# Layer 1's attention with the queries on the partitions: maxima and sums from the full scores, exponentials transposed on TensorE, values in two products

## The chip, the cores and the metric

One core of one Trainium2 chip runs the kernel. The metric is the device time of one execution in microseconds (us). TensorE (PE) multiplies and writes PSUM, VectorE (DVE), ScalarE (ACT) and GpSimd (POOL) compute, SyncE (SP) issues transfers. Each engine takes its instructions in the order written; semaphores tie the engines together.

## The reference

A two-layer backbone in float32 over 1024 latent tokens and 256 context tokens, width 1024. Layer 0 has a pooling mixer beside differential attention, layer 1 has latent attention with 16 heads, and each layer ends in a SwiGLU network. The change is in layer 1's attention alone, whose core is

```python
MLA_HEADS, MLA_QK, MLA_V = 16, 96, 64
def attn_core(q, k, v, scale):
    s = jnp.einsum('bqhd,bkhd->bhqk', q.astype(F32), k.astype(F32)) * scale
    p = jax.nn.softmax(s, axis=-1)
    return jnp.einsum('bhqk,bkhe->bqhe', p, v.astype(F32)).astype(v.dtype)
```

for each head with q of 1024 x 96, k of 1280 x 96 (1024 latents, 256 context tokens) and v of 1280 x 64. The output (64 features of each head, for 1024 queries) goes, transposed, to the product with `w_out`.

## The kernel before

Products run in a rounded float32 form (fp32r). To keep float32's accuracy each operand is split into a high part (rounded) and a low part (the rest), and a product is made of three: high x high, high x low, low x high (`products`, L158 to L166). Every such matmul is recorded at L164.

`attention1` (L1184) walks 16 heads, each in `KS` = 10 steps of 128 keys. Keys lie on the partitions:

- `scores` (L1337): for 128 keys and 2 x 512 queries three products each, with 97 rows: the 97th row adds the query's negative maximum. They fill two pairs of PSUM banks in turn.
- ACT takes the exponential of each 128x512 block twice from PSUM, once rounded into `ph` (L1490) and once in full into `p` (L1491). POOL makes the low part `pl` = `p` - `ph` (L1546).
- `value` (L1339): three products of 512 queries for 128 keys: values' high part and a block of ones with `ph`, values' low part with `ph`, and high part and ones with `pl` (L1347 to L1349). The ones give the sums on 64 further rows. Both halves accumulate in banks 4 and 5 over the ten steps.
- The maximum must be known before the scores, so `aux` works one head ahead in banks 6 and 7: the high parts' scores with queries on the partitions (L1316, L1321), maxima on DVE (L1392, L1394), and a turn of the negative maxima into a row (L1312, L1387).
- Each head's keys and queries are loaded into one `stage` buffer from DRAM (`load_stage`, L1178, two DMAs), and split into parts by DVE (L1432 to L1445) and ACT (L1506, L1511). Values are loaded and split too (L1515, L1424).
- The output is copied by ACT (L1520), the sums go by DMA to columns, are inverted on DVE (L1450) and come back by DMA as rows, DVE multiplies (L1461), and ACT and DVE split the result into `oh` and `ol` (L1524, L1466).

At the end of the stage POOL splits the first three blocks of `w_out` (`split_block`, L131), then the next stage, `mixer_ffn`, starts.

Layer 0's attention (`attention0`, L175) already has queries on the partitions: one exponential over 1280 columns with its sum (L413), transposes with the identity as moving operand (L341), a copy of the turned block by ACT (L423), and maxima over 1024 columns (L465).

Of the kernel before, what the change touches and what calls it, by code (L numbers as in the profile page):

```python
# [10 lines left out]
F32 = mybir.dt.float32  # L11
# [8 lines left out]
T = LAT + CTX  # L20
# [1163 lines left out]
def attention1(e, oh, ol, residual, mixp, w_out, ring_at):  # L1184


    nc, S = e.nc, e.scratch
    with ExitStack() as ctx:
# [15 lines left out]
        AUX = MAXES + 2
# [7 lines left out]
        def whole_values(par):  # L1212
            return vs[:, par, :, 2 * VD1:3 * VD1].bitcast(F32)
# [4 lines left out]
        def low_values(par):  # L1218
            return vs[:, par, :, 2 * VD1:3 * VD1]

        def whole_queries(a, b):
            return e.stage[0:QK1, T + a:T + b]

        def unit(u):


            return (u // 2, u % 2) if u < 16 else (2 * (u - 16), 2)

        def walk(eng, step):


            def head(h, par, tiles, more=True):
                for kk in range(KS):
                    step(h, par, tiles, kk, more)
            head(0, 0, (0, None))
            with each(eng, HEADS1 // 2 - 1) as i:
                head(i * 2 + 1, 1, (i, i))
                head(i * 2 + 2, 0, (i + 1, i))
            head(HEADS1 - 1, 1, (HEADS1 // 2 - 1,) * 2, False)

        with nc.Block() as block:
            @block.sync
            def _(sp):
                free_at_start(sp, [(s["auxr"], 2), (s["exp"], 8), (s["pv"], 2), (s["raw"], 1),
                                   (s["whole"], 1), (s["ohi"], 1), (s["out"], 1), (s["neg"], 1)])
                sp.sem_inc(s["begun"], 1)

                def keys_and_queries(h):
                    sp.wait_ge(s["qklo"], h * 2)
                    load_stage(e, sp, h)  # L1250

                def values(h, par, first=False):
                    if not first:
                        sp.wait_ge(s["pv"], h * KS - KS + 2)
                    sp.dma_start(whole_values(par), S["v1"][:, :, bass.ds(h * VD1, VD1)].rearrange("t p v -> p t v")).then_inc(s[f"v{par}"], 16)

                def reciprocals(g):

                    sp.wait_ge(s["raw"], g + 2)
                    sp.dma_start(sums[:, :], raw[64:65, :].rearrange("o (p x) -> o p x", p=128)).then_inc(s["sums"], 16)  # L1260
# [2375 lines left out]
```

## Time and profile before

| | before |
|---|---|
| median of 3 runs | 3268.74 us (3265.78 to 3274.6) |
| span of the profiled execution | 3271.7 us |
| PE busy | 3100.0 us, 95% |
| DVE / ACT / POOL busy | 1864.1 / 1003.9 / 1887.5 us |
| layer 1's attention | from 1896.7 to 2484.1 us |

The profiled execution's time from outside is not shown apart; its span lies within the range of the runs, 3.0 us above their median. "Busy" is the time in which an engine has at least one instruction in flight. For PE the matmuls overlap, so a group's count times its duration is more than it costs: what a matmul costs is the distance to the next start. A queue's order matters as much as its sum: an instruction waits for everything written ahead of it on its engine.

### The profile page before, as it was taken

What the parts mean: (1) busy time and instruction counts of PE and PEld (TensorE: products, weight loads), DVE (VectorE), ACT (ScalarE), POOL (GpSimd) and SP (SyncE); (2) the same over time, 40 slices, a digit from 0 to 9 for tenths busy, and PEclk for the clock granted to TensorE, in tenths of its full rate; (3) what the DMA queues carried; (4) which work ended last, traced back from release to release, by engine and by line L of the source; (5) the groups of instructions that cost most, each with busy time, mean ns of one, the idle gap of its engine ahead of it and who ended that gap; (6) DMA issues with size and microseconds to landing.
All of it is one profiled execution on the core that took longest, in us unless ns stands there. A gap on an engine that the chain in (4) does not pass through costs nothing. (4 is left out here: it accounts for less than half of the span.)

```text
span 3271.7 us, 43749 instructions
## 1 busy us (share of the span) xinstructions
PE 3100.0 (95%) x14814; PEld 2549.7 (78%) x14814; DVE 1864.1 (57%) x2502; ACT 1003.9 (31%) x1761; POOL 1887.5 (58%) x1700
## 2 busy tenths in 40 slices
PE   7998998999999999999898979999998999999999
PEld 6777876788888888888786757777776778888887
DVE  5585665555444444444535557777766765454454
ACT  4323675140000000000333447676672311010110
POOL 3584775652222222222433258888888688888884
PEclk9999998999999999999999989999999999999999
DMA  6367223322122121211122441111114111111112
GB/s 234 111 201 202 69 57 120 123 71 67 63 64 64 64 64 58 63 59 59 51 80 98 144 137 40 47 40 39 47 29 146 61 45 58 45 51 58 52 47 81
DMA packets 123537, 262.52 MB, mean 80 GB/s; under 512 B 35184, under 2 KB 66160, under 8 KB 123312
## 3 DMA queue, kind: packets, MB, share of 16 engines
q1 hardware_dynamic: 110256, 217.76, 21.2%
q10 hardware_dynamic: 13184, 43.52, 4.4%
q8 instruction: 54, 0.88, 0.1%
q14 instruction: 43, 0.35, 0.0%
HBM read 217.60 MB, written 43.58 MB: 80 GB/s over the span
## 5 line engine op out<-in xcount | busy, mean ns | idle before, releaser
L1546 POOL TENSOR_TENSOR a_pl<-a_p,a_ph 128x512 fp32r<-128x512 f32 x320 | 450.7, 1430 | 103.4 <-ACT a_p L1491 98.4
L2483 DVE SCALAR_TENSOR_TENSOR residual<-ps,mod,residual 128x512 f32<-128x512 f32 (+1 forms) x440 | 302.8, 696 | 312.0 <-PE ps L164 312.0
L128 POOL TENSOR_TENSOR small<-ident 128x1 f32<-128x1 f32 x108 | 41.6, 385 | 704.0 <-PE ps L164 407.3
L164 PE MATMUL ps<-mixed_hi,l_whi 128*128 128x512 f32 (+1 forms) x1200 | 426.4, 355 | 6.0 <-PE ps L164 4.0
L164 PE MATMUL ps<-mixed_lo,l_whi 128*128 128x512 f32 (+1 forms) x1200 | 425.5, 355 | 0.0
L164 PE MATMUL ps<-mixed_hi,l_wlo 128*128 128x512 f32 (+1 forms) x1200 | 425.2, 354 | 0.0
L164 PE MATMUL ps<-hidden,l_whi 128*128 128x512 f32 (+1 forms) x1056 | 284.2, 357 | 6.3 <-POOL l_wlo L139 5.1
L164 PE MATMUL ps<-a_q,a_k 97*128 97x512 f32 x960 | 273.2, 398 | 1.2 <-POOL a_q L1565 1.2
L164 PEld LDWEIGHTS ps<-mixed_hi,l_whi 128*128 128x128 f32 x1200 | 227.3, 189 | 40.0 <-issue 8.1
L164 PEld LDWEIGHTS ps<-mixed_lo,l_whi 128*128 128x128 f32 x1200 | 227.4, 189 | 31.5
L164 PEld LDWEIGHTS ps<-mixed_hi,l_wlo 128*128 128x128 f32 x1200 | 227.1, 189 | 31.7
L1490 ACT ACTIVATE a_ph<-ps 128x512 fp32r<-128x512 f32 x320 | 192.4, 601 | 179.9 <-PE ps L164 179.0
L139 POOL TENSOR_TENSOR l_wlo<-l_raw,l_whi 128x1024 fp32r<-128x1024 f32 x88 | 230.6, 2620 | 7.3
L164 PE MATMUL ps<-hidden,whi 128*128 128x512 f32 x704 | 221.0, 396 | 6.5 <-POOL wlo L1849 3.5
L1392 DVE TENSOR_REDUCE a_top<-ps 128x1 f32<-128x512 f32 x256 | 172.3, 687 | 95.6 <-PE ps L1316 95.6
L164 PEld LDWEIGHTS ps<-hidden,l_whi 128*128 128x128 f32 x1056 | 188.2, 190 | 35.4 <-POOL l_wlo L139 5.2
L2255 ACT ACTIVATE hidden<-gated 128x512 fp32r<-128x512 f32 (+1 forms) x70 | 39.5, 565 | 564.2 <-DVE gated L2472 564.1
L164 PEld LDWEIGHTS ps<-a_q,a_k 97*128 97x128 f32 x960 | 179.9, 191 | 38.3 <-issue 1.4
L1849 POOL TENSOR_TENSOR wlo<-raw,whi 128x512 fp32r<-128x512 f32 x144 | 187.2, 1300 | 12.0
L1491 ACT ACTIVATE a_p<-ps 128x512 f32<-128x512 f32 x320 | 193.2, 604 | 0.0
L164 PE MATMUL ps<-hidden,l_wlo 128*128 128x512 f32 (+1 forms) x528 | 187.7, 356 | 0.0
L2472 DVE TENSOR_TENSOR gated<-gated,ps 128x512 f32<-128x512 f32 (+1 forms) x70 | 42.1, 604 | 217.2 <-PE ps L164 208.4
(355 smaller groups left out, 7413.6 us busy)
## 6 DMA issues: line engine op xcount, KB each, us to landing
l_raw<-in_w_ffn SPq DMA_DIRECT2D x66, 512.0 KB, 3.6
raw<-in_w_ffn SPq DMA_DIRECT2D x66, 512.0 KB, 3.7
l_vraw<-in_mod_t ACTq DMA_DIRECT2D x48, 512.0 KB, 3.7
f_vraw<-in_mod_t ACTq DMA_DIRECT2D x24, 512.0 KB, 4.1
a_k<-scratch_k SPq DMA_DIRECT2D x32, 320.0 KB, 7.0
f_raw<-in_w_in SPq DMA_DIRECT2D x16, 512.0 KB, 5.2
l_raw<-in_w_out SPq DMA_DIRECT2D x16, 512.0 KB, 3.8
raw<-in_w_out SPq DMA_DIRECT2D x16, 512.0 KB, 4.5
```

The source lines that it names most:

```text
L128: e.nc.gpsimd.tensor_tensor(e.spare[:, 0:1], e.ident[:, 0:1], e.ident[:, 0:1], ALU.mult)
L139: nc.gpsimd.tensor_tensor(e.wlo[:, s, 0:n], e.raw[:, s, 0:n], e.whi[:, s, 0:n].bitcast(F32), ALU.subtract).then_inc(e.split_done, 1)
L164: last = nc.tensor.matmul(out, a, b, start=at == 0, stop=at == n - 1)
L1392: nc.vector.tensor_reduce(top[:, q:q + 1, c], e.ps[:, bank:bank + BANK], AX.X, ALU.max).then_inc(s["auxr"], 1)
L1490: nc.scalar.activation(ph[:, kk % 2, c], b, ACT.Exp).then_inc(s["exp"], 1)
L1491: nc.scalar.activation(p[:, kk % 2, c], b, ACT.Exp).then_inc(s["exp"], 1)
L1546: nc.gpsimd.tensor_tensor(pl[:, kk % 2, c], p[:, kk % 2, c], ph[:, kk % 2, c].bitcast(F32), ALU.subtract).then_inc(s["pl"], 1)
L1849: nc.gpsimd.tensor_tensor(wl[:, slot(pos), :], of, wh[:, slot(pos), :].bitcast(F32), ALU.subtract).then_inc(s["half"], 1)
L2255: nc.scalar.activation(hh[:, y, a:a + w], hm[:, a:a + w], ACT.Copy).then_inc(s["hi"], 1)
L2472: nc.vector.tensor_tensor(hm[:, a:a + w], sg[:, a:a + w], e.ps[:, 3 * BANK + a:3 * BANK + a + w], ALU.mult).then_inc(s["prod"], 1)
L2483: last = nc.vector.scalar_tensor_tensor(h[:, m, a:a + w], e.ps[:, o:o + w], e.mod[:, g, c:c + 1], h[:, m, a:a + w], ALU.mult, ALU.add)
```

## The change

It rewrites `attention1`. Work now goes in 32 half heads H (head H // 2, 512 queries), each with `KS` = 10 steps of 128 keys; a query tile n has 128 queries, four per half.

- Scores have queries on the partitions: a tile's 1280 scores (1024 latents in two groups, 256 context keys) fill 2.5 PSUM banks; the two tiles in flight share the middle bank for the context. They are made one half ahead, or two (tile 0), one group per step as `GROUPS` lists.
- DVE takes the maximum of the whole scores (`top`), ACT one exponential over 1280 columns with the maximum as bias and the sum as second output (`exps`). They are taken at steps 0, 2, 5 and 7 (`TAKEN`). `aux`, the 97th row and the ones are gone.
- `turn` transposes the four tiles' exponentials for 128 keys into one bank (two banks in turn); ACT copies them rounded (`high`), DVE makes the low part from PSUM (`low`).
- `value` has two products: high and low parts of the values lie side by side as 128 columns and give 64 rows each; ACT copies one set of rows, DVE the other (`copy_out`), POOL adds them, multiplies by the inverse sums (`output`) and makes the low part (`output_low`).
- Keys, queries and values are split on POOL. Sums are inverted as columns, written to DRAM as a row (`row`) and read back spread (`spread`).
- The loops are written out (no `Fori`).

The diff, cut to its core:

```diff
-        UNITS = {0: range(0, 3), 1: range(3, 5), 2: range(5, 8), 3: range(8, 11), 4: range(11, 14), 5: range(14, 16), 6: range(16, 18),
-                 7: range(18, 20), 8: range(20, 22)}
+        SB, TB, OB = (0, LAT + CTX), 5 * BANK, 7 * BANK
+        LATENT_AT, CONTEXT_AT = (0, CTX), (LAT, 0)
+        GROUPS = (("l", 1, 1, 0), ("l", 1, 1, 1), ("l", 1, 2, 0), ("l", 1, 2, 1), ("c", 1, 2, 0), ("l", 1, 3, 0), ("l", 1, 3, 1),
+                  ("l", 2, 0, 0), ("l", 2, 0, 1), ("c", 2, 0, 0))
+        TAKEN = {0: (1, 0), 2: (1, 1), 5: (1, 2), 7: (1, 3)}
...
+            @block.tensor
+                def arrived(n):
+                    h, q = divmod(n, 8)
+                    if q == 0:
+                        pe.wait_ge(s["klo"], h + 1)
+                        pe.wait_ge(s["qlo"], h + 2 if h else 1)
+                def latent(n, x):
+                    if x == 0:
+                        arrived(n)
+                        if n >= 2:
+                            pe.wait_ge(s["exp"], n - 1)
+                    last = product(n, x * BANK, BANK, SB[n % 2] + LATENT_AT[n % 2] + x * BANK)
+                def context(n):
+                    if n:
+                        pe.wait_ge(s["exp"], n)
+                    for x in (n, n + 1):
+                        last = product(x, LAT, CTX, SB[x % 2] + CONTEXT_AT[x % 2])
+                def turn(j):
+                    H, kk = divmod(j, KS)
+                    if kk == 0:
+                        pe.wait_ge(s["exp"], 4 * H + 4)
+                    if j >= 2:
+                        pe.wait_ge(s["pl"], j - 1)
+                    for y in range(4):
+                        n = 4 * H + y
+                        a, o = key_column(n, kk), TB + j % 2 * BANK + y * 128
+                        last = nc.tensor.transpose(e.ps[:, o:o + 128], P[:, n % 8, a:a + 128], e.ident[:])
+                def value(j):
+                    H, kk = divmod(j, KS)
+                    if kk == 0:
+                        if H % 2 == 0:
+                            pe.wait_ge(s["vlo"], H // 2 + 1)
+                        if H:
+                            pe.wait_ge(s["oa"], H)
+                            pe.wait_ge(s["ob"], H)
+                    pe.wait_ge(s["pl"], j + 1)
+                    both = vs[:, H // 2 % 2, kk, :]
+                    nc.tensor.matmul(e.ps[:, OB:OB + BANK], both, ph[:, j % SLOTS, :], start=kk == 0, stop=False)
+                    nc.tensor.matmul(e.ps[:, OB:OB + BANK], both, pl[:, j % SLOTS, :], start=False, stop=kk == KS - 1).then_inc(s["pv"], 1)
...
+                turn(0)
+                for j in range(STEPS):
+                    H, kk = divmod(j, KS)
+                    if j + 1 < STEPS:
+                        turn(j + 1)
+                    kind, ahead, y, x = GROUPS[kk]
+                    if H + ahead <= LAST:
+                        scores(kind, 4 * (H + ahead) + y, x)
+                    if j:
+                        value(j - 1)
...
+            @block.vector
+                def top(n):
+                    dve.wait_ge(s["lat"], n + 1)
+                    dve.wait_ge(s["ctx"], n // 2 + 1)
+                    if n % 2:
+                        dve.wait_ge(s["exp"], n)
+                    nc.vector.tensor_reduce(neg[:, n % 4:n % 4 + 1], e.ps[:, SB[n % 2]:SB[n % 2] + T], AX.X, ALU.max, negate=True)\
+                      .then_inc(s["neg"], 1)
+                for j in range(STEPS):
+                    H, kk = divmod(j, KS)
+                    if taken(j) is not None:
+                        top(taken(j))
+                    if j + 1 < STEPS:
+                        low(j + 1)
+                    if kk == 0 and H:
+                        copy_out(H - 1)
+                    if kk == 8 and H < LAST:
+                        recip(H + 1)
...
+            @block.scalar
+                for j in range(STEPS):
+                    H, kk = divmod(j, KS)
+                    if j + 1 < STEPS:
+                        high(j + 1)
+                    if kk == 0 and H:
+                        copy_out(H - 1)
+                    if taken(j) is not None:
+                        exps(taken(j))
+                    if kk == 5 and H:
+                        out_high(H - 1)
...
+            @block.gpsimd
+                for H in range(1, LAST):
+                    h = H // 2
+                    if H % 2:
+                        pool.wait_ge(s["vlo"], h + 2)
+                        if h + 2 < HEADS1:
+                            keys_high(h + 2)
+                            pool.wait_ge(s["khi"], h + 3)
+                        output(H - 1)
+                        pool.wait_ge(s["whole"], H)
+                        if h + 2 < HEADS1:
+                            keys_low(h + 2)
+                            pool.wait_ge(s["klo"], h + 3)
+                        output_low(H - 1)
+                        pool.wait_ge(s["olo"], H)
+                        if h + 2 < HEADS1:
+                            queries_high(h + 2)
+                    else:
+                        if h + 1 < HEADS1:
+                            pool.wait_ge(s["qhi"], h + 2)
+                        output(H - 1)
+                        output_low(H - 1)
+                        pool.wait_ge(s["olo"], H)
+                        if h + 1 < HEADS1:
+                            queries_low(h + 1)
+                            pool.wait_ge(s["qlo"], h + 3)
+                            values(h + 1)
```

## Rows read from the trace of the kernel before

**Rows 1.** The page, part 1: busy us of each engine, share, instructions

```profile
PE 3100.0 (95%) x14814; PEld 2549.7 (78%) x14814; DVE 1864.1 (57%) x2502; ACT 1003.9 (31%) x1761; POOL 1887.5 (58%) x1700
```

**Rows 2.** Busy time in stretches: length, busy by engine (instructions), PE clock, DMA share, GB/s

```profile
1896.70:1918.40 21.70, 16.98 (x41) 11.20 (x41) 13.62 (x23) 6.24 (x10) 17.93 (x13) 0.50 0.30 69
1918.40:2465.00 546.60, 534.35 (x2377) 410.95 (x2376) 386.56 (x464) 379.06 (x708) 445.25 (x317) 0.99 0.17 47
2465.00:2484.10 19.10, 4.59 (x19) 2.65 (x17) 11.90 (x11) 5.00 (x7) 15.90 (x13) 0.76 0.24 83
```

**Rows 3.** Timeline, layer 1's attention: start us, us, engine, line, operation, count [idle before]

```profile
1904.59 4.27 DVE L1392 TENSOR_REDUCE a_top<-ps 128x1 f32<-128x512 f32 x7
...
2204.72 0.85 PE L164 MATMUL ps<-a_q,a_k 97*128 97x512 f32 x3
...
2205.64 0.40 PE L1347 MATMUL ps<-a_ph,a_v 128*128 128x512 f32 x1
...
2432.69 0.40 PE L1321 MATMUL ps<-a_k,a_q 96*128 96x256 f32 x2
```

**Rows 4.** Timeline of ACT: copies of two heads' outputs, one after the other

```profile
2061.48 1.02 ACT L1520 ACTIVATE a_raw<-ps 128x1024 f32<-128x1024 f32 x1
2096.10 1.02 ACT L1520 ACTIVATE a_raw<-ps 128x1024 f32<-128x1024 f32 x1
```

**Rows 5.** Timeline, layer 0's attention, whose operations the change uses

```profile
382.05 0.15 DVE L479 TENSOR_REDUCE a_negmax<-a_max 128x1 f32<-128x2 f32 x1
...
382.30 1.33 ACT L413 ACTIVATE a_p<-ps,a_negmax 128x1280 f32<-128x1280 f32 x1 [0.96 <-DVE a_negmax L479]
...
382.84 0.60 PE L341 MATMUL ps<-ident,a_p 128*128 128x128 f32 x4
...
383.27 1.89 PE L355 MATMUL ps<-a_pt,a_v 128*128 128x256 f32 x8
383.52 0.19 ACT L413 ACTIVATION_READ_ACCUMULATOR a_p<-ps,a_negmax 128x1 f32 x1
383.61 0.59 ACT L423 ACTIVATE a_pt<-ps 128x512 f32<-128x512 f32 x1
...
384.09 1.33 ACT L413 ACTIVATE squares<-ps,a_negmax 128x1280 f32<-128x1280 f32 x1
...
385.95 0.60 PE L341 MATMUL ps<-ident,a_p 128*128 128x128 f32 x4
...
386.58 0.60 ACT L423 ACTIVATE a_pt<-ps 128x512 f32<-128x512 f32 x1 [1.08 <-PE ps L341]
```

**Rows 6.** Groups of DVE by line and form: busy us, mean ns, idle before, releaser

```profile
L1392 DVE TENSOR_REDUCE a_top<-ps 128x1 f32<-128x512 f32 x256 | 172.3, 687 | 95.6 <-PE ps L1316 95.6
L465 DVE TENSOR_REDUCE a_max<-ps 128x1 f32<-128x1024 f32 x64 | 78.1, 1220 | 48.1 <-PE ps L316 48.1
...
L3270 DVE TENSOR_TENSOR f_ol<-ps,f_oh 128x512 fp32r<-128x512 f32 x20 | 13.5, 681 | 3.6 <-ACT f_oh L3114 3.6
```

**Rows 7.** Groups of POOL in the stretch from 1890 to 2480 us

```profile
L1546 POOL TENSOR_TENSOR a_pl<-a_p,a_ph 128x512 fp32r<-128x512 f32 x320 | 450.7, 1430 | 103.4 <-ACT a_p L1491 98.4
L139 POOL TENSOR_TENSOR wlo<-raw,whi 128x1024 fp32r<-128x1024 f32 x3 | 7.9, 2624 | 0.3
...
L137 POOL TENSOR_SCALAR whi<-raw 128x1024 fp32r<-128x1024 f32 x3 | 3.1, 1043 | 0.0
...
L1565 POOL TENSOR_TENSOR a_q<-stage,a_q 96x1024 fp32r<-96x1024 f32 x1 | 2.3, 2342 | 0.0
```

**Rows 8.** Timeline of PE: the first products behind two of its longer idle times

```profile
1749.90 0.47 PE L164 MATMUL ps<-h_wkh,hidden 128*128 128x512 f32 x1 [3.78 <-DVE h_qn L1107]
...
2643.80 0.72 PE L2054 MATMUL ps<-l_factor,whi 128*128 128x512 f32 x2 [3.21 <-POOL l_factor L1902]
```

**Rows 9.** Busy time in the stretch 2.1 us behind the first of them

```profile
1752.00:1755.00 3.00, 3.00 (x9) 2.34 (x8) 1.88 (x3) 0.64 (x2) 2.92 (x5) 0.57 0.25 92
```

**Rows 10.** DMA issues from 1890 to 2480 us: count, KB each, median us to landing

```profile
stage<-scratch_k SPq DMA_DIRECT2D x16, 480.0 KB, 4.3
```

More of the change, by code:

```diff
@@ new lines, in attention1 @@
+        ph, pl = at_above("a1_ph", [128, SLOTS, BANK], F32R), at_above("a1_pl", [128, SLOTS, BANK], F32R)
+        oa, ob, rec = (at_above("a1_" + x, [128, BANK], F32) for x in ("oa", "ob", "rec"))
+        neg, sums, cols = at_above("a1_neg", [128, 8], F32), at_above("a1_sums", [128, 8], F32), at_above("a1_cols", [128, 2, 4], F32)
+        assert above <= nc.sbuf_top
+        s = {x: sem("a1_" + x) for x in ("khi", "qhi", "first", "klo", "qlo", "vhi", "vlo", "v0", "v1", "lat", "ctx", "neg", "exp", "turn", "ph", "pl", "pv",
+                                         "oa", "ob", "sum", "whole", "ohi", "olo", "cols", "row", "rec", "x")}
@@ L1218, in low_values, with place, rows @@
         def low_values(par):
[L1219 to L1239, printed above, removed]
+            return vs[:, par, :, VD1:2 * VD1]
+        def place(buf, H):
+            h, c = divmod(H, 2)
+            return buf[64 * (h % 2):64 * (h % 2) + 64, h // 2, c * BANK:(c + 1) * BANK]
+        def rows(buf, H):
+            return buf[64 * (H // 2 % 2):64 * (H // 2 % 2) + 64, :]
         with nc.Block() as block:
@@ L1243, in _ @@
             def _(sp):
[L1244 to L1255, printed above, removed]
@@ L1281, in _ @@
-                reciprocals(HEADS1 - 2)
-                sp.wait_ge(s["st"], 2 * KS * HEADS1)
+                row(0)
+                for H in range(HALVES1):
+                    h = H // 2
+                    if H % 2 == 0 and 2 <= h + 1 < HEADS1:
+                        values(h + 1)
+                    spread(H)
+                    if H % 2 == 0 and h + 2 < HEADS1:
+                        stage(h + 2)
+                    if H < LAST:
+                        row(H + 1)
+                sp.wait_ge(s["lat"], TILES)
@@ L1464, in low @@
-                def low(g, par, tile):
-                    dve.wait_ge(s["ohi"], g + 2)
-                    nc.vector.tensor_tensor(place(ol, par, tile), whole[64 * par:64 * par + 64, :],
-                                            place(oh, par, tile).bitcast(F32), ALU.subtract).then_inc(s["out"], 1)
-                nc.vector.tensor_copy(ident[:], e.ident[:]).then_inc(s["unit"], 1)
-                for u in range(AUX):
-                    read_aux(0, 0, u, True)
-                walk(dve, step)
@@ new lines, in output_low @@
+                def output_low(H):
+                    pool.wait_ge(s["ohi"], H + 1)
+                    low(place(ol, H), rows(oa, H), place(oh, H), "olo")
+                for x, n in (*e.vstored, *e.stored):
+                    pool.wait_ge(x, n)
+                pool.wait_ge(e.stage_q, 16)
+                high(qs[0:QK1, 0, 0, BANK:LAT], whole_queries(BANK, LAT), "qhi")
+                pool.wait_ge(s["qhi"], 1)
+                pool.wait_ge(s["qlo"], 1)
+                low(qs[0:QK1, 0, 1, BANK:LAT], whole_queries(BANK, LAT), qs[0:QK1, 0, 0, BANK:LAT], "qlo")
```

439 lines of the change are left out of this document (179 added, 260 removed).

## The prediction

> **What bounds the kernel now.** I read the page first: PE is busy 95% of the span [rows 1]. Then the busy time of three stretches of layer 1's attention: start, heads, end, from 1896.7 us to the first matmul of the next stage at 2484.1 [rows 2]. In the middle stretch PE is busy 534.4 of 546.6 us at a granted clock of 0.99; POOL has 445, DVE 387, ACT 379. So PE bounds it by its own work. The timeline gives the price of that work: from 2204.72 to 2205.64 run four products of 512 columns, 0.23 us each; two of 256 columns take 0.40 with 0.28 for one, so they stand 0.12 apart [rows 3]. ScalarE's copy of each head's output comes every 34.62 us [rows 4]: that is the head's period.
>
> **PE's part of the change.** The maximum's products per head (16 of 512 columns, 8 of 256, and 8 of 128) go: 3.7 + 1.0 + some 0.7 us. Scores keep 30,720 columns but are cut 1024 + 256: 48 x 0.23 + 24 x 0.12 = 14.0 us, as 60 x 0.23 = 13.9 before. Values go from 60 to 40 products: 13.9 to 9.3 us. Turning the exponentials adds 80 transposes. Layer 0 has just these: four start 0.43 us before the next kind [rows 5], 0.108 each, 8.6 us. New sum 31.9 us per head, 15.9 per half head (512 queries, ten steps of 1.59: turn 0.43, score group 0.70, value 0.46). If PE still set the pace, heads would be 2.7 us shorter. The Trainium skill ("TensorE: Matmul & The Clock Gate", Part 4: PE-mode transpose) gives some 275 ns for one transpose inside a kernel; paid in full that would make a half head 22.6 us. The rows have that duration too (0.60 for four spaced 0.108, so 0.28 for one), but the spacing is what PE pays.
>
> **The other engines' parts.** Per half head DVE does 4 maxima over 1280 columns, 10 low parts from PSUM, one output copy; ACT does 4 exponentials over 1280, 10 high parts, 2 small copies. A maximum takes 0.687 us over 512 and 1.220 over 1024 [rows 6], so 1.49 over 1280 by that slope (bounds: 1.37, two of 512; 1.72, 2.5 times the 512 row); I take 1.49, near the 1024 row. A low part from PSUM takes 0.68; queued, it frees DVE after 0.61, as seven maxima of 0.687 took 4.27 [rows 3, 6]. ACT's exponential is followed by the next instruction after 1.31, and its sum is read at 1.41; copies follow after 0.48 and end at 0.59 [rows 5]. Sums of what they occupy: DVE 4 x 1.42 + 10 x 0.61 + 0.6 + 0.2 = 12.5 us, ACT 4 x 1.31 + 10 x 0.48 + 2 x 0.5 = 11.0, both under 15.9. So none is full; but now they pass each tile back and forth, in written order, and that has to be laid out.
>
> **The handoffs.** DVE to ACT costs 0.10 us (382.20 to 382.30); a turn's transposes to ACT 0.63 from their start (385.95 to 386.58) [rows 5]. For ACT to DVE and to PE I take 0.1 too. Bounds 0 and 0.2 for each.
>
> **One half head, from the start of its first PE step (0).** PE step j runs turn(j+1), a score group, value(j-1). Turn(j+1) needs low(j-1), since it takes its bank. ACT's order is high(j+1), then at steps 0, 2, 5, 7 an exponential; DVE's is the maximum (same steps), then low(j+1). A maximum of an odd tile also waits for the even tile's exponential, a tile's score group for the exponential two tiles back. With the queues as the half before leaves them (its last low part started 0.26 before 0):
> - Maximum 0 runs from 0.35 to 1.84, low(1) 1.77 to 2.45, DVE's output copy 2.38 to 3.07. PE's last value of the old half ends at 1.75; ACT copies it from 1.78 (free 2.26), and only then does exponential 0, free 3.57. Value(0) needs both copies: 3.18 in place of 2.72.
> - High(2) waits behind exponential 0 and ends 4.17, low(2) 4.27 to 4.88; maximum 1 is queued behind it and gives 6.37; exponential 1 6.47 to 7.78.
> - Low(3) waits behind maximum 1 (6.30 to 6.98), so turn(5) and step 4 start at 7.09; its context group needs exponential 1: 8.00. High(4) waits behind exponential 1 and ends 8.38, low(4) and low(5) to 9.70; maximum 2 gives 11.19; exponential 2 11.29 to 12.60.
> - The output's high part follows, 0.5, to 13.10; high(7) 13.70, low(7) to 14.41; maximum 3 gives 15.90; exponential 3 from 16.00, complete 17.42.
> - PE's steps so start at 0, 1.59, 3.64, 5.23, 7.09, 9.27, 10.86, 12.45, 14.59. In step 9 turn(10), the first of the next half, needs exponential 3: 17.53; that PE step ends at 19.14.
>
> The next half's first low part then stands 0.28 before its step, as assumed at the start, so the loop closes: **19.14 us, not 15.9**. PE's waits along it add up to the same: value(0) for DVE's output copy 0.46, step 4 0.75 (low(3), then exponential 1 for the shared context bank), step 5 0.09, step 8 0.55, step 9 1.35 (sum 3.2). Nine handoffs of 0 or 0.2 instead of 0.1 make it 18.2 or 20.0; three maxima of 1.37 or 1.72 lie on it too, -0.4 or +0.7.
>
> **A second wait, once per head.** `queries_low(h+1)` is now POOL's, in its even halves, behind `output(H-1)` and `output_low(H-1)`. But PE's step 7 of that very half starts head h+1's first scores: `arrived` asks for `qlo` at 12.88. POOL cannot have it: `output_low` waits for the output's high part, which ACT runs after exponential 2 and ends at 13.2. Then output_low, 64x512: 1.27 (between 1.17, half of 96x1024's 2.34, and the mean 1.43 of 128x512), and queries_low, 96x1024: 2.34 [rows 7]. PE resumes at 17.05. This stall of 4.2 us is in 14 halves (H = 2 to 28). PE would wait for exponential 3 until 17.53 anyway, so the stall replaces that wait and part of it is free. From 17.05 at full clock the rest of step 7 (1.16) and steps 8 and 9 (3.2) end at 21.4: +2.3.
>
> **The clock after that stall.** Where PE had idled 3.78 us the clock fell soon after it resumed, while an idle of 3.21 us was followed by two products in 0.72 us, full pace [rows 8]; the stretch behind the first has clock 0.57 and 9 products in 3 us [rows 9], 0.43 each. An idle of 4.2 us lies on the bad side. I let one such stretch of 3 us run at 1.2 GHz: half of it, 1.5 us, is lost (bounds 0 and 3). Such a half is then 22.9 us.
>
> **Hidden parts.** The stage's loads land 4.3 us after issue [rows 10]; keys for head h+2 are asked for at about 17 of an even half, so they are there at 21.5, before POOL turns to them, and are needed a head later. The row of sums (cols, row, spread) has a whole half head. POOL's sum is some 18 us of 42. If a load took 15 us more, these would surface; nothing near that is seen.
>
> **Start and end.** Start: keys' and queries' parts to about 1901, tile 0's scores at half clock 4 us, four tiles of maximum and exponential in series, 4 x 3.1, plus a context wait of 0.7: the first step at 1918.5, as late as now (bounds 5 us either way). Last two halves: H = 30 has no scores beyond step 6: 18.5. H = 31 has neither scores nor exponentials: ten steps at half of turn-high-low, (0.63 + 0.59 + 0.1 + 0.68 + 0.1)/2 = 1.06: 10.6. POOL has to end too: it splits three weight blocks after output_low(30), at 8.5 of H = 31; a block takes 1.04 + 2.62 [rows 7], so it ends at 19.5.
>
> **The sum.** 1918.5 + 16 x 19.14 (H = 0 and the odd ones to 29) + 14 x 22.9 + 18.5 + 19.5 + 0.5 for the next stage's start = 2583.8, against 2484.1: **+100 us**. What follows the stage is untouched. On the profiled span of 3271.7 that is 3371; the median of the runs is 3.0 lower: **3368 us**.
>
> **Rivals.**
> - The clock holds through the stall: 14 x 1.5 less, 3347. For it: an idle of 3.21 did no harm. Against: 3.78 did. 15%.
> - No stall at step 7, because ACT reaches the output's high part well ahead (it needs `whole`, ready near 6): 14 x 3.8 less, 3315. Against: ACT's written order puts it behind exponential 2. 12%.
> - The other side, faster: the loop closes under PE's work, because lows and maxima overlap more than I laid out; halves of 15.9: 1918.5 + 30 x 15.9 + 14 + 20 = 2430, 54 us less than 2484, so 3215. It decides once the mean half falls below 17.6 ((2484.1 - 1918.5 - 38.5) / 30). For it: DVE and ACT have 12.5 and 11.0 us of work. Against: the written order with maximum and exponential in series four times per half. 9%; another 3% for a time within the measurement.
> - More stalls than laid out: the clock low twice as long, or POOL's 2.34 and 1.27 stretched towards DVE's contended 1.43 mean: 14 x 2 to 3 us more, near 3403. 13%.
> - The forecast as summed: 48%.
>
> **Numbers.** Handoffs move 30 halves by 0.9 each, 27 us either way, maxima by -11 to +21. The range takes in the no-clock and the no-stall case and the worse one: 3312 to 3410. What a measurement can tell from no change is about 0.3%, 10 us: faster 9%, same 3%, slower 88%.
>
> **What would show it.** Right: ACT's output copies every 42 us per pair of halves, halves alternating near 19 and 23; PE busy near 32 of 42 us; a PE wait near 4 us on POOL's queries, 14 times, with the clock at 0.5 behind it; PE waits on ACT's exponential of about 1 us per half and on DVE's low parts; no DMA wait. The transposes' part of PE 0.108 each. Wrong: halves of equal length (no wait on the queries), PE busy above 90% in the stretch (the loop is hidden), or maxima over 1280 far from 1.49 us.

## The result, and the profile after

Before 3268.89 us, after 3387.47 us (medians of 4 runs each; the changed kernel's lie between 3386.27 and 3388.52). The ratio is 1.036, with a 95% interval of 1.0346 to 1.0375: slower by 118.6 us. The prediction was 3368 us in a range of 3312 to 3410. The profiled execution's span is 3386.4 us, against 3271.7.

Part 1 of the page, which answers to [rows 1]:

```profile
PE 3128.0 (92%) x15454; PEld 2579.8 (76%) x15454; DVE 1870.4 (55%) x2521; ACT 1008.4 (30%) x1680; POOL 1694.3 (50%) x1555
```

POOL lost 193 us of work (1887.5 to 1694.3), and DVE and ACT have as much as before. No engine's share has grown, and the kernel is slower: the loss lies in waits and in the clock. Busy time in three stretches of the new kernel (columns as in [rows 2]): the start of the stage, its half heads, its end:

```profile
1896.70:1921.00 24.30, 15.60 (x52) 11.77 (x53) 8.66 (x8) 8.23 (x10) 14.27 (x10) 0.64 0.75 237
1921.30:2586.00 664.70, 567.14 (x3018) 443.15 (x3017) 402.17 (x506) 384.91 (x630) 256.74 (x177) 0.94 0.18 39
2586.00:2601.10 15.10, 0.76 (x3) 0.35 (x3) 3.70 (x5) 1.22 (x2) 10.85 (x9) 0.61 0.31 116
```

The middle stretch grew from 546.6 to 664.7 us. PE is busy in 85% of it instead of 98%, at a mean clock of 0.94 instead of 0.99. DVE has work for 402 of 665 us and ACT for 385.

The groups that the change brought (page, part 5):

```profile
L164 PE MATMUL ps<-a_k,a_q 96*128 96x512 f32 (+1 forms) x1152 | 322.0, 401 | 78.7 <-issue 55.7
L1400 DVE TENSOR_TENSOR a_pl<-ps,a_ph 128x512 fp32r<-128x512 f32 x320 | 217.1, 687 | 264.4 <-ACT a_ph L1467 262.9
L1353 PE MATMUL ps<-ident,a_p 128*128 128x128 f32 x1280 | 206.1, 286 | 25.6 <-ACT a_p L1459 18.1
L1459 ACT ACTIVATE a_p<-ps,a_neg 128x1280 f32<-128x1280 f32 x128 | 170.0, 1328 | 135.0 <-DVE a_neg L1394 134.2
L1394 DVE TENSOR_REDUCE a_neg<-ps 128x1 f32<-128x1280 f32 x128 | 189.6, 1481 | 10.2 <-PE ps L164 7.0
```

The maximum over 1280 columns takes 1.481 us (1.49 was taken), the low part from PSUM 0.687 (0.68), the exponential 1.328.

The waits, stretch 1900 to 2600 us: who waited for whom, us in total, times, longest:

```profile
DVE a_pl L1400 <- ACT a_ph L1467: 262.9, 146, 4.7
...
ACT a_p L1459 <- DVE a_neg L1394: 134.2, 98, 6.8
...
PE ps L164 <- issue: 55.7, 14, 4.1
...
SPq L1279 <- DMA scratch_sum<-a_cols: 69.4, 27, 7.6
```

DVE waits for ACT while ACT waits for DVE: that is the loop of handoffs. The third row is the second wait of the forecast: 14 times, 55.7 us, 3.98 each. PE is at the first scores of head h+1 then (L164, step 7 of the even halves 2 to 28).

Here is one half head, H = 9, in rows picked from the timelines of ACT, DVE and PE (start, duration, engine; `...` marks rows left out). The first row is the copy of half 8's output, which comes in step 0 of H = 9. The last rows are ACT's copies of halves 9, 10 and 11, which answer to [rows 4]:

```profile
2112.46 0.60 ACT L1473 ACTIVATE a_oa<-ps 64x512 f32<-64x512 f32 x1 [0.57 <-PE ps L1367]
2113.08 1.33 ACT L1459 ACTIVATE a_p<-ps,a_neg 128x1280 f32<-128x1280 f32 x1
2114.40 1.08 ACT L1467 ACTIVATE a_ph<-ps 128x512 fp32r<-128x512 f32 x2
2115.02 0.69 DVE L1400 TENSOR_TENSOR a_pl<-ps,a_ph 128x512 fp32r<-128x512 f32 x1 [1.43 <-ACT a_ph L1467]
2115.63 1.48 DVE L1394 TENSOR_REDUCE a_neg<-ps 128x1 f32<-128x1280 f32 x1
2117.14 1.33 ACT L1459 ACTIVATE a_p<-ps,a_neg 128x1280 f32<-128x1280 f32 x1 [1.67 <-DVE a_neg L1394]
...
2121.80 1.33 ACT L1459 ACTIVATE a_p<-ps,a_neg 128x1280 f32<-128x1280 f32 x1 [0.68 <-DVE a_neg L1394]
...
2126.38 1.33 ACT L1459 ACTIVATE a_p<-ps,a_neg 128x1280 f32<-128x1280 f32 x1 [1.67 <-DVE a_neg L1394]
2127.85 0.66 PE L1353 MATMUL ps<-ident,a_p 128*128 128x128 f32 x4 [1.04 <-ACT a_p L1459]
...
2131.30 0.59 ACT L1473 ACTIVATE a_oa<-ps 64x512 f32<-64x512 f32 x1 [0.55 <-PE ps L1367]
...
2155.54 0.59 ACT L1473 ACTIVATE a_oa<-ps 64x512 f32<-64x512 f32 x1 [0.57 <-PE ps L1367]
...
2174.66 0.59 ACT L1473 ACTIVATE a_oa<-ps 64x512 f32<-64x512 f32 x1 [0.55 <-PE ps L1367]
```

Count from the first copy, which stood at 1.78 of the half in the forecast. Exponentials follow 0.62, 4.68, 9.34 and 13.92 us later; laid out were 0.48, 4.69, 9.51 and 14.22. Between 2113.08 and 2117.14 the loop can be seen: exponential, high part, low part (DVE waits 1.43), maximum (1.48), next exponential (ACT waits 1.67). Halves 9 and 11 last 18.84 and 19.12 us from copy to copy, the even half between them 24.24. In H = 9 PE is busy 17.1 of the 18.84 us.

The stall in that even half (H = 10), on the timeline, and the busy time around two such stalls, 3 us each behind the first stretch:

```profile
2142.66 1.26 POOL L1505 TENSOR_TENSOR o_lo<-a_oa,o_hi 64x512 fp32r<-64x512 f32 x1 [7.39 <-ACT o_hi L1477]
...
2144.00 2.34 POOL L1505 TENSOR_TENSOR a_q<-stage,a_q 96x1024 fp32r<-96x1024 f32 x1
...
2146.44 1.62 PE L164 MATMUL ps<-a_k,a_q 96*128 96x512 f32 x3 [3.92 <-issue]
```

```profile
2142.00:2146.50 4.50, 0.58 (x6) 0.38 (x4) 2.69 (x3) 2.83 (x6) 3.68 (x3) 0.92 0.05 17
2146.50:2149.50 3.00, 3.00 (x10) 2.41 (x10) 0.00 (x0) 0.14 (x2) 2.20 (x2) 0.50 0.71 195
2149.50:2152.50 3.00, 3.00 (x12) 2.41 (x10) 0.78 (x2) 0.60 (x1) 1.26 (x1) 0.50 0.54 100
2152.50:2155.50 3.00, 3.00 (x21) 2.60 (x20) 2.11 (x3) 1.20 (x2) 0.00 (x0) 0.99 0.00 0
...
2189.90:2192.90 3.00, 2.98 (x10) 2.40 (x11) 0.00 (x0) 0.36 (x2) 2.27 (x2) 0.54 0.68 181
2192.90:2195.90 3.00, 3.00 (x18) 2.61 (x18) 1.07 (x3) 1.19 (x2) 1.26 (x1) 0.90 0.54 114
```

POOL waits for ACT's `o_hi`, makes `o_lo` (1.26) and the queries' low part (2.34), and PE goes on 0.1 us later. Then PE runs at half clock (0.50, 1.2 GHz): for 6 us behind the first stall, for a little over 3 behind the second. This alternates through the stage: even halves last 24.25 and 23.09 us in turn, 23.67 on average. Odd halves last 18.84 and 19.14 in turn, 18.99 on average.

The end of the stage, timeline of SyncE, POOL and PE:

```profile
2574.57 0.36 SPq L1272 DMA_DIRECT2D scratch_sum<-a_cols  x1
2582.63 0.33 SPq L1279 DMA_DIRECT2D a_rec<-scratch_sum  x1
2582.82 1.28 POOL L1505 TENSOR_TENSOR o_lo<-a_oa,o_hi 64x512 fp32r<-64x512 f32 x1 [2.77 <-ACT o_hi L1477]
2583.06 2.25 SPq L122 DMA_DIRECT2D raw<-in_w_out  x3
2589.63 0.19 POOL L128 TENSOR_TENSOR small<-ident 128x1 f32<-128x1 f32 x1 [5.52 <-issue]
...
2601.08 0.76 PE L164 MATMUL ps<-o_hi,whi 128*128 128x512 f32 x1 [14.12 <-PEq L1254]
```

POOL is through with half head 30 at 2584.10 and then waits 5.52 us for the three blocks of `w_out`. SyncE asks for them at 2583.06 only, because it first sat at the read-back of the last sums, whose write had been issued at 2574.57.

### The profile page after: what moved, and what is told of

Same layout as the page of the kernel before. It is cut to its first block and busy times, and to the rows that moved or that the text cites. A ratio compares the mean times of both kernels' runs of the same rounds, so it can differ in the third digit from the quotient of the medians.

```text
span 3386.4 us, 43429 instructions
## 1 busy us (share of the span) xinstructions
PE 3128.0 (92%) x15454; PEld 2579.8 (76%) x15454; DVE 1870.4 (55%) x2521; ACT 1008.4 (30%) x1680; POOL 1694.3 (50%) x1555
## 5 line engine op out<-in xcount | busy, mean ns | idle before, releaser
L164 PE MATMUL ps<-mixed_hi,l_whi 128*128 128x512 f32 (+1 forms) x1200 | 426.4, 355 | 6.0 <-PE ps L164 4.0
L164 PE MATMUL ps<-mixed_lo,l_whi 128*128 128x512 f32 (+1 forms) x1200 | 425.4, 355 | 0.0
L164 PE MATMUL ps<-mixed_hi,l_wlo 128*128 128x512 f32 (+1 forms) x1200 | 425.2, 354 | 0.0
L164 PE MATMUL ps<-a_k,a_q 96*128 96x512 f32 (+1 forms) x1152 | 322.0, 401 | 78.7 <-issue 55.7
L1400 DVE TENSOR_TENSOR a_pl<-ps,a_ph 128x512 fp32r<-128x512 f32 x320 | 217.1, 687 | 264.4 <-ACT a_ph L1467 262.9
L164 PE MATMUL ps<-hidden,l_whi 128*128 128x512 f32 (+1 forms) x1056 | 284.1, 357 | 6.3 <-POOL l_wlo L139 5.1
L164 PEld LDWEIGHTS ps<-a_k,a_q 96*128 96x128 f32 x1152 | 188.8, 203 | 105.0 <-issue 58.7
L164 PEld LDWEIGHTS ps<-mixed_hi,l_whi 128*128 128x128 f32 x1200 | 227.3, 189 | 40.0 <-issue 8.1
L164 PEld LDWEIGHTS ps<-mixed_lo,l_whi 128*128 128x128 f32 x1200 | 227.4, 189 | 31.7
L164 PEld LDWEIGHTS ps<-mixed_hi,l_wlo 128*128 128x128 f32 x1200 | 227.1, 189 | 31.8
L1353 PEld LDWEIGHTS ps<-ident,a_p 128*128 128x128 f32 x1280 | 159.9, 147 | 93.8 <-DVE a_pl L1400 37.1
L1353 PE MATMUL ps<-ident,a_p 128*128 128x128 f32 x1280 | 206.1, 286 | 25.6 <-ACT a_p L1459 18.1
L164 PE MATMUL ps<-hidden,whi 128*128 128x512 f32 x704 | 219.2, 393 | 7.2 <-POOL wlo L1872 4.3
L1467 ACT ACTIVATE a_ph<-ps 128x512 fp32r<-128x512 f32 x320 | 182.4, 593 | 142.4 <-PE ps L1353 140.5
L164 PEld LDWEIGHTS ps<-hidden,l_whi 128*128 128x128 f32 x1056 | 188.2, 190 | 35.4 <-POOL l_wlo L139 5.2
L1459 ACT ACTIVATE a_p<-ps,a_neg 128x1280 f32<-128x1280 f32 x128 | 170.0, 1328 | 135.0 <-DVE a_neg L1394 134.2
L1394 DVE TENSOR_REDUCE a_neg<-ps 128x1 f32<-128x1280 f32 x128 | 189.6, 1481 | 10.2 <-PE ps L164 7.0
```

What stands on the lines that cost most here:

```text
L164: last = nc.tensor.matmul(out, a, b, start=at == 0, stop=at == n - 1)
L1353: last = nc.tensor.transpose(e.ps[:, o:o + 128], P[:, n % 8, a:a + 128], e.ident[:])
L1394: nc.vector.tensor_reduce(neg[:, n % 4:n % 4 + 1], e.ps[:, SB[n % 2]:SB[n % 2] + T], AX.X, ALU.max, negate=True)\
L1400: nc.vector.tensor_tensor(pl[:, j % SLOTS, :], e.ps[:, o:o + BANK], ph[:, j % SLOTS, :].bitcast(F32), ALU.subtract)\
L1459: nc.scalar.activation(P[:, n % 8, :], e.ps[:, SB[n % 2]:SB[n % 2] + T], ACT.Exp, bias=neg[:, n % 4:n % 4 + 1], accum_out=sums[:, n % 8:n ...
L1467: nc.scalar.activation(ph[:, j % SLOTS, :], e.ps[:, o:o + BANK], ACT.Copy).then_inc(s["ph"], 1)
```

## The experiments

Times are medians; each ratio is to the kernel before, run on the same chip, with its 95% interval. That kernel's own median was 3268.9 us beside the change, 3265.3 beside the first four experiments, 3269.4 beside the next three and 3269.1 beside the last, so differences in us across these groups are good to some 4 us. The halves are distances between ACT's output copies.

### The queries' low part first

```diff
                     else:
                         if h + 1 < HEADS1:
-                            pool.wait_ge(s["qhi"], h + 2)
+                            queries_low(h + 1)
+                            pool.wait_ge(s["qlo"], h + 3)
                         output(H - 1)
                         output_low(H - 1)
                         pool.wait_ge(s["olo"], H)
                         if h + 1 < HEADS1:
-                            queries_low(h + 1)
-                            pool.wait_ge(s["qlo"], h + 3)
                             values(h + 1)
```

> The changed kernel with one POOL step moved: in even halves the low part of the next head's queries is made first, before the output's sum, product and low part. Theory (the queries' low part stands behind ACT's high part of the output, PE idles some 4 us for it and comes back at half clock): even halves fall from 23.7 us on average to the odd ones' 19.0, 14 x 4.7 = 66 us less than 3387: 3322, PE clock 1.0 in all heads. Rival (the even halves are long for another reason, such as the values' or the stage's loads, or the clock falls by itself): 3387, halves still alternate.

Measured: 3323.08 us, ratio 1.0175 (1.0158 to 1.0192), 64 us less than the change. All halves from H = 1 to 30 last 18.83 to 19.14 us, even ones too. Busy time of one stretch in the changed kernel, then of the same one in this:

```profile
1921.30:2440.00 518.70, 444.59 (x2364) 348.64 (x2363) 314.31 (x394) 299.57 (x491) 204.32 (x140) 0.94 0.19 41
```

```profile
1921.30:2440.00 518.70, 468.96 (x2624) 363.71 (x2624) 348.00 (x437) 331.51 (x545) 231.28 (x159) 1.00 0.21 47
```

The clock is 1.00 and 2624 products fit where 2364 did. So 14 stalls cost 64.4 us, 4.6 each, by POOL's order alone; the even halves themselves say 23.67 - 18.98 = 4.7. The rest of the loss, 58 us against the 3265.3 of the kernel before, is not this wait.

### Filling the stall

In the same halves PE repeats the transposes of step 8 (six times in all, into the same bank) just ahead of the wait for the queries; POOL's order is that of the change.

```diff
-                    for y in range(4):
+                    again = 5 if kk == 8 and H % 2 == 0 and 2 <= H < LAST - 1 else 0
+                    for y in [*range(4)] * (1 + again):
```

> The changed kernel with its POOL order as it is, and useless work added for PE: in the 14 even halves with the stall, the four transposes of step 8 are issued six times over instead of once (the same data to the same place, some 2 us), just before PE waits for the queries. The wait ends when it did, only the idle time is cut from about 4 to about 2 us. Theory (half of what the even halves lose is the clock that falls in the idle time): even halves 21.4 us instead of 23.7, 14 x 2.2 = 31 us less: 3356, and the clock stays near 1.0 behind the wait. Rival (the clock falls for another reason, or idle time of 2 us is enough): no gain, 3387 or a little more.

Measured: 3360.99 us, ratio 1.0296 (1.0278 to 1.0313): 26.5 us less, with 280 transposes more. The half H = 10 runs some 8 us earlier here than in the change. The first product behind its stall, and the busy time in the stall and behind it:

```profile
2138.62 0.94 PE L164 MATMUL ps<-a_k,a_q 96*128 96x512 f32 x3 [1.74 <-issue]
```

```profile
2134.10:2138.60 4.50, 2.78 (x25) 2.55 (x24) 2.78 (x3) 2.81 (x6) 3.62 (x2) 1.00 0.05 16
2138.60:2141.60 3.00, 2.98 (x16) 2.48 (x17) 0.48 (x1) 0.82 (x3) 2.29 (x2) 1.00 0.69 188
```

PE is busy 2.78 of 4.50 us instead of 0.58, its idle time shrinks from 3.9 to 1.74 us, and the clock stays at 1.00. Ten of the 14 even halves last 21.36 to 21.51 us, the 21.4 of the forecast at full clock. The other four still last near 23.1, and over them the clock is 0.93 instead of 1.00 (0.52 from 2098 to 2101 us, behind the stall of H = 8), although PE idled no longer there: 1.74 to 1.90 us in all 14. Why the clock fell in these four is open. So the stall itself costs 21.4 - 19.0 = 2.4 us, and the low clock behind it 23.67 - 21.4 = 2.3, against the 1.5 that were taken.

### Each maximum twice

From here on all kernels have the queries first. Each maximum is taken twice, once into a column that nobody reads.

```diff
+                    nc.vector.tensor_reduce(twice[:, n % 4:n % 4 + 1], e.ps[:, SB[n % 2]:SB[n % 2] + T], AX.X, ALU.max, negate=True)
                     nc.vector.tensor_reduce(neg[:, n % 4:n % 4 + 1], e.ps[:, SB[n % 2]:SB[n % 2] + T], AX.X, ALU.max, negate=True)\
                       .then_inc(s["neg"], 1)
```

> As e1_queries_first, and DVE takes each tile's maximum twice, the first time into a column nobody reads. DVE's work grows from some 12.5 to 18.2 us per half head, still under the 19.0 that a half takes. Theory (maximum, exponential, high and low part follow one another in the written order; three maxima lie on the chain that closes a half): halves grow by at least 3 x 1.4, 5 us with the fourth half hidden: 24 us, 31 halves and the start: 3322 + 160 = 3482. Rival (a half is set by PE's or by an engine's sum, DVE has 6 us to spare): 3322, no change.

Measured: 3492.16 us, ratio 1.0695 (1.0673 to 1.0716), 169 us more than the first experiment. Group of the added maxima, and the busy time:

```profile
L1395 DVE TENSOR_REDUCE a_twice<-ps 128x1 f32<-128x1280 f32 x128 | 189.6, 1482 | 10.9 <-PE ps L164 7.7
```

```profile
1921.30:2440.00 518.70, 389.22 (x2042) 293.17 (x2042) 390.51 (x426) 258.64 (x424) 176.41 (x121) 0.96 0.17 37
```

In the first experiment DVE was idle for a third of the stretch (348 of 519 us busy), and yet 128 x 1.48 = 190 us of added work cost 169. The maximum lies on the loop. Thirty halves last 24.05 us on average instead of 18.98, the 24 of the expectation, which is 152 us of the 169. The first output copy comes 14.7 us later (1957.91 against 1943.26), where the expectation's 160 us leave some 10 for the start and H = 0. Of these 14.7, the start's four maxima in series are 5.9, and its first product is 1.2 later. Over six halves the clock is 0.93, over the others 1.00, which adds some 4 us; what brings it down here no run isolates.

### One value product in place of two

This kernel leaves out the product with the exponentials' low part `pl`, so its output lacks that part.

```diff
-                    nc.tensor.matmul(e.ps[:, OB:OB + BANK], both, ph[:, j % SLOTS, :], start=kk == 0, stop=False)
-                    nc.tensor.matmul(e.ps[:, OB:OB + BANK], both, pl[:, j % SLOTS, :], start=False, stop=kk == KS - 1).then_inc(s["pv"], 1)
+                    nc.tensor.matmul(e.ps[:, OB:OB + BANK], both, ph[:, j % SLOTS, :], start=kk == 0, stop=kk == KS - 1).then_inc(s["pv"], 1)
```

> As e1_queries_first, and the values have one product per step instead of two: the low part of the exponentials is left out of the sum (it is still made). PE's work falls by 10 x 0.23 = 2.3 us per half. Theory (PE isn't the bound of a half, only the few PE steps on the chain matter): halves 18.5 instead of 19.0, 3322 - 15 = 3307. Rival (PE's work sets the pace, stalls only follow from it): 32 x 2.3 = 74 us less, 3248.

Measured: 3320.82 us, ratio 1.017 (1.015 to 1.019), only 2.3 us less than the first experiment. The busy time:

```profile
1921.30:2440.00 518.70, 434.99 (x2372) 324.94 (x2371) 353.10 (x441) 333.94 (x550) 234.29 (x160) 0.98 0.21 47
```

PE was relieved of 320 products at 0.23 us, 74 us. Most halves last 18.4 or 18.68 us instead of 18.83 or 19.14; six last 19.96 to 21.07. The loop gave some 0.45 us per half, 13 us in all, and most of that went back. So PE's own sum does not set the pace. The trace has the clock at 0.86 to 0.92 over just these six halves and at 0.97 or 1.00 over the others from H = 1 to 29; they are 10 us longer than their kind. No wait of PE from 1921.3 to 2440 us is above 1.3 us, so a long stall isn't needed for a fall; why it fell in these six is open.

### Two edits of the order

```diff
                 for j in range(STEPS):
                     H, kk = divmod(j, KS)
                     if j + 1 < STEPS:
                         turn(j + 1)
+                    if j and kk == 0:
+                        value(j - 1)
...
-                    if j:
+                    if kk:
                         value(j - 1)
...
-                    if kk == 5 and H:
+                    if kk == 6 and H:
                         out_high(H - 1)
```

On PE the old half's last value comes ahead of the score group, so that the output copies start earlier; on ACT the output's high part moves off the stretch between exponentials 2 and 3.

> As e1_queries_first, with two instructions moved along their queues and no work changed: ACT makes the output's high part at step 6 instead of step 5 (so it no longer stands ahead of high(7), on the chain between exponential 2 and maximum 3, 0.5 us), and in step 0 PE issues the old half's last values ahead of the score group (the output copy and exponential 0 behind it come 0.7 us earlier). Theory (the written order makes the chain): some 1.0 to 1.2 us less per half, 17.9 instead of 19.0, 30 halves: 3323 - 33 = 3290. Rival (the loop is set by the data alone, or by some engine's sum): 3323, as no work is taken away.

Measured: 3286.14 us, ratio 1.0057 (1.0042 to 1.0073), 37 us less than the first experiment. Every half up to H = 29 lasts 17.81 us, with the same instructions. Only their order is another, so it was the order that held them.

### The whole order laid out anew

Score groups, maxima and exponentials go to other steps, laid out by hand as in the prediction. Exponentials come ahead of the high part of their step, except in step 5.

```diff
-        GROUPS = (("l", 1, 1, 0), ("l", 1, 1, 1), ("l", 1, 2, 0), ("l", 1, 2, 1), ("c", 1, 2, 0), ("l", 1, 3, 0), ("l", 1, 3, 1),
-                  ("l", 2, 0, 0), ("l", 2, 0, 1), ("c", 2, 0, 0))
-        TAKEN = {0: (1, 0), 2: (1, 1), 5: (1, 2), 7: (1, 3)}
+        GROUPS = {1: (("l", 1, 1, 0), ("l", 1, 1, 1)), 2: (("l", 1, 2, 0), ("l", 1, 2, 1)), 4: (("c", 1, 2, 0),), 5: (("l", 1, 3, 0),),
+                  6: (("l", 1, 3, 1),), 7: (("l", 2, 0, 0),), 9: (("l", 2, 0, 1), ("c", 2, 0, 0))}
+        TOPS, EXPS = {0: 0, 1: 1, 4: 2, 6: 3}, {1: 0, 3: 1, 5: 2, 8: 3}
...
-                    if j + 1 < STEPS:
+                    if j + 1 < STEPS and kk not in (4, 6):
+                        turn(j + 1)
+                    for kind, ahead, y, x in GROUPS.get(kk, ()):
+                        if H + ahead <= LAST:
+                            scores(kind, 4 * (H + ahead) + y, x)
+                    if j + 1 < STEPS and kk in (4, 6):
                         turn(j + 1)
```

> As e1_queries_first, with all four queues' orders laid out anew and the same work: DVE's maxima at steps 0, 1, 4, 6 (before: 0, 2, 5, 7), ACT's exponentials apart from them at steps 1, 3, 5, 8 and three of them ahead of the high part, tile 1's scores both in step 1, tile 2's both in step 2, tile 0's second group in step 9, and in steps 4 and 6 the score group ahead of the transposes. Theory (order alone costs 3 us of a half; PE's own work is 15.9): halves near 16.4, 30 x 2.6 = 78 us less than 3323: 3245, faster than the kernel before. Rival (the handoffs cost the same in any order, as each tile must pass PE, DVE, ACT, PE, ACT and DVE): 3290 to 3323.

Measured: 3246.81 us, ratio 0.9931 (0.9916 to 0.9946): faster than before. The busy time:

```profile
1921.30:2440.00 518.70, 515.26 (x3002) 416.63 (x3001) 404.76 (x502) 383.31 (x626) 256.73 (x176) 1.00 0.24 50
```

Halves last 16.4 to 16.9 us, 16.5 on average; PE is busy in 99.3% of the stretch, and 3002 products fit where the change had 2364. This is PE's own sum at last. The forecast had 15.9, 0.6 us too little.

### The blocks of `w_out` asked for earlier, twice

The order laid out anew, in which SyncE asks for the three blocks ahead of the last `spread`:

```diff
+                    if H == LAST:
+                        sp.wait_ge(s["lat"], TILES)
+                        for N in range(RING):
+                            load_block(e, sp, mixp, 0, N, w_out[N, :, :])
                     spread(H)
...
-                sp.wait_ge(s["lat"], TILES)
-                for N in range(RING):
-                    load_block(e, sp, mixp, 0, N, w_out[N, :, :])
```

> As e6_order, and SP asks for the next stage's first three weight blocks ahead of the last row of inverse sums, instead of behind it. In the changed kernel POOL waited 5.5 us for these blocks at the end, and the next stage starts when POOL has split them. Theory: 5 to 7 us less than e6_order, 3239. Rival (POOL or the last half's values end as late anyway): as e6_order.

Measured: 3247.13 us, ratio 0.9937 (0.9923 to 0.9951): nothing gained. SyncE and POOL at its end, and then the transfers from 2437 to 2445 us:

```profile
2434.70 0.36 SPq L1269 DMA_DIRECT2D scratch_sum<-a_cols  x1
2435.16 1.40 SPq L122 DMA_DIRECT2D raw<-in_w_out  x3
2444.38 0.33 SPq L1276 DMA_DIRECT2D a_rec<-scratch_sum  x1
...
2448.39 0.25 POOL L128 TENSOR_TENSOR small<-ident 128x1 f32<-128x1 f32 x1 [4.14 <-issue]
```

```profile
DMA packets 44, 0.18 MB, mean 23 GB/s; under 512 B 0, under 2 KB 0, under 8 KB 44
```

The blocks were asked for 6.5 us earlier (2435.16, against 2441.67 in the kernel with the new order), but now directly behind the row of sums, 512 elements of 4 bytes. That write is known to be done only 9.7 us later (2444.38), and in the 8 us before that only 0.18 MB moved in all, of the blocks' 1.5 MB. They landed 13.9 us after issue, and POOL began hardly earlier than in the experiment before (2448.52). That the write is what holds them is so far only argued from the order of the queue. The next kernel asks for them behind `spread(30)` and ahead of `row(31)`:

```diff
                     spread(H)
...
+                    if H == LAST - 1:
+                        sp.wait_ge(s["lat"], TILES)
+                        for N in range(RING):
+                            load_block(e, sp, mixp, 0, N, w_out[N, :, :])
...
-                sp.wait_ge(s["lat"], TILES)
-                for N in range(RING):
-                    load_block(e, sp, mixp, 0, N, w_out[N, :, :])
```

> The kernel of e6_order, in which SyncE asks for the three blocks of w_out behind spread(30) and ahead of row(31). In e6 and e7 GpSimd began the split of these blocks at 2448.5 us, some 4 us after its last low part of head 30; in e7 the blocks were queued behind the row of head 31 (512 elements of four bytes), 13.5 us from issue to landing, and nothing was gained. Theory: it is that place in SyncE's queue which holds the split; ahead of the row the blocks land while GpSimd still works, the split begins 4 us earlier, and the time is 3242 us. Rival: the split is not what the next stage waits for, or the row of head 31 is now held up by the blocks as they were by it: 3247 us as before, or up to 4 us more.

Measured: 3240.32 us (5 runs, 3237.10 to 3243.33), ratio 0.9911 (0.9897 to 0.9924): 6.5 us less than with the new order alone. The blocks land 5.3 us after issue. SyncE and POOL:

```profile
2425.53 1.30 SPq L122 DMA_DIRECT2D raw<-in_w_out  x3
2430.10 0.38 SPq L1269 DMA_DIRECT2D scratch_sum<-a_cols  x1
2439.18 0.33 SPq L1276 DMA_DIRECT2D a_rec<-scratch_sum  x1
...
2438.35 1.28 POOL L1508 TENSOR_TENSOR o_lo<-a_oa,o_hi 64x512 fp32r<-64x512 f32 x1 [2.77 <-ACT o_hi L1477]
2439.71 0.19 POOL L128 TENSOR_TENSOR small<-ident 128x1 f32<-128x1 f32 x1
```

POOL goes from half head 30's low part straight to the split, without a gap. PE's first product of the next stage starts at 2452.06, 0.3 us after POOL's third split ends (2451.72), and 9.5 us after ACT's last output copy instead of 14.8. The row of sums is as slow as ever (9.1 us from write to read-back) but delays nothing. The rival, that the split is not what the next stage waits for, is out. This version beats the kernel before by 0.9% and the change by 147 us.

## Why the prediction came out as it did

The direction and the range held, and so did the loop and the stall as mechanisms; the time was 19.5 us short. The account runs from the first step of the stage to the first product of the next. Its first step is reckoned back from ACT's copy of H = 0: 1941.80, less 1.78 and less 19.14, is 1920.9.

| step of the forecast | forecast | measured | difference |
|---|---|---|---|
| first step | 1918.5 | 1920.9 | +2.4 |
| odd halves and H = 0 | 19.14 | 18.99 | 15 x -0.15 = -2.2 |
| even halves 2 to 28 | 22.9 | 23.67 | 14 x 0.77 = +10.8 |
| H = 30 | 18.5 | 17.92 | -0.6 |
| from H = 31's first step to the next stage | 20.0 | 27.0 | +7.0 |
| next stage begins | 2583.8 | 2601.1 | +17.3 |

Outside the stage the profiled execution is 2.3 us shorter (3386.4 - 3271.7 = 114.7, of which the stage has 117.0). The median lies 1.1 above its span, not 3.0 below: 17.3 - 2.3 + 4.1 = 19.1.

- **The loop of handoffs: held.** Forecast 19.14 us, measured 18.83 to 19.14, and PE waits in steps 4, 8 and 9 as laid out; in the last step it waits 1.04 for exponential 3, of 1.35 forecast. The first experiment shows all halves at that length. The third and fourth show what sets it: more work on DVE's maximum costs nearly in full, less work on PE next to nothing. PE's own part was mis-sized all the same: 15.9 us of a half, with 3.2 of waits, were forecast, but PE is busy 17.1 of the 18.84 us of H = 9 and idle 1.8, and 16.5 is what a half takes where PE sets the pace (sixth experiment). That didn't move the forecast, as PE's work fits beside the loop; the sign of "PE busy near 32 of 42 us" was missed with it (36.9 of 43.1 in H = 9 and 10, part of it at half clock).
- **The stall at the queries' low part: held.** 14 waits of 3.98 us, forecast 4.2; without them the even halves equal the odd ones. The second experiment has the 21.4 us at full clock, in ten of 14.
- **The clock after the stall: right in sign, too small.** This is the term that was mis-sized most: 1.5 us taken from a single stretch of 3 us at half clock [rows 8, 9], measured 2.3, because the low stretch lasts 6 us every other time (24.25 - 21.4 = 2.9 us lost then, 23.09 - 21.4 = 1.7 the other times). Its upper bound of 3 held the value. Why it alternates is open.
- **The end: the step that failed.** The forecast let POOL split the blocks as soon as it was through with half head 30 (8.5 of H = 31: 2582.6, measured 2582.8 to 2584.1) and never asked when the blocks would be there. The paragraph on hidden parts named the row of sums and gave it "a whole half head"; the last half head is only 11 us long, and the load behind the row's read-back in SyncE's queue waits with it. That is 5.5 of the 7.0 us; the other 1.5 is that POOL's last low part, laid out to end at 2582.6, only ended at 2584.1. The eighth experiment shows it: with the blocks asked for ahead of the row the wait is gone. The seventh shows that a place right behind the row's write doesn't help. It would have been found by following each of the queues over the end, SyncE's too.
- **The start**: PE's first product is at 1901.28, as taken; from there to the first step it took 19.6 us instead of 17.5. The trace shows where: the fourth exponential's sum was read at 1918.74, close to the 1918.5 of the forecast, but PE's queue still had the next two tiles' context scores (six products of 256 columns, to 1920.24 at clock 0.50) and the first turn ahead of the first step. The forecast had left both out.
- **Transposes.** The Trainium skill ("TensorE: Matmul & The Clock Gate", Part 4: PE-mode transpose) has some 275 ns for one; the group's duration agrees (286 ns). But a half with 40 of them lasts 16.5 us in the sixth experiment, where 40 x 0.286 = 11.4 us beside 11.6 us of scores and values would make 23.0. The spacing of 0.108 was the right price.

**The rivals.** "The clock holds" is out: 0.50 in the windows. "No stall", 3315, did not happen, but it was made in the first experiment and came to 3323.1; the difference, 8.1, is near the 7.0 + 2.4 of start and end. "Faster, as the loop closes under PE's work" was wrong for this order and right for another: it was to decide below a mean half of 17.6 us. With halves of 17.81 the kernel is 17 us slower than before, with 16.5 us it is 23 us faster; between the two a microsecond per half is worth some 30 us, so the point is at 17.25. It lies lower than the forecast's 17.6 by the later start and end. "More stalls than laid out", 3403, was half right: its clock, low twice as long, came every other time.

## What to carry to other kernels

Where tiles pass back and forth between two engines, lay out the order by hand over a full period before adding up anyone's work: here DVE and ACT were busy 12.7 and 12.0 us in a half, PE's work was 16.5, and the written order made 19 us of it, and 16.5 after nothing but moves. Follow every queue to the end of a stage, the one that only issues transfers too, and ask what is written ahead of the next stage's loads. Put what another engine waits for ahead of what only has to be done sometime: one moved instruction on POOL was worth 64 us.

## What was not expected

- A write of 512 elements of 4 bytes (2 KB) is known to be complete 8 to 10 us after issue (8.06 in the changed kernel, 9.7 and 9.1 in the last two experiments), where 480 KB land in 4.3 [rows 10], and in the seventh experiment large loads issued right behind it on the same queue hardly moved until then (0.18 MB in 8 us), while ahead of it they landed in 5.3 us. What holds them there no run isolates. The Trainium skill ("DMA: Bandwidth & Descriptors", Rules for kernel authors) says that a non-contiguous last dimension is lowered to one descriptor per element and should be rearranged; the trace of the change agrees. Its transfers from 2574.3 to 2582.6 us, where SyncE issued nothing but this write:

```profile
DMA packets 528, 0.00 MB, mean 0 GB/s; under 512 B 528, under 2 KB 528, under 8 KB 528
```

- The stretch at half clock behind nearly equal stalls (3.9 and 4.1 us) lasts 6 us and a little over 3 us in turn. Behind stalls of 1.74 to 1.90 us in the second experiment the clock held ten times and fell four times, and in the fourth it fell in six halves without any stall above 1.3 us. So the length of one idle time doesn't decide alone.
- Work that nobody reads, put into a stall, made the kernel 26.5 us faster. It is no remedy (moving one instruction on POOL gave 64 us), but it separates the price of a wait from that of the clock behind it.
